# A two-layer transformer block: the shared expert's down projection moved behind the routed experts

## The chip, the cores and the metric

The kernel runs on one core of a Trainium2 chip. The metric is the device time of one execution in microseconds (us); the median of three runs stands for a kernel. The profile is of one execution.

## The reference, cut to what matters

256 tokens of width 1024 go through two layers. Each layer mixes tokens (three kinds of attention, gated and projected), normalizes, and then runs a mixture of experts. Its weights alone are 64 experts of 3 MB a layer, in float32.

```python
def reference(x, c, ...):
    for l in range(2):
        ...                                   # modulation from c
        u = x * (1 + sc1) + sh1
        y = token_mixing(u, ...)              # ends in merged @ w_out
        x = layer_norm(ALPHA * x + (1 + g1) * y, ln1_g[l], ln1_b[l])
        u = x * (1 + sc2) + sh2
        y = moe_ffn(u, ...)
        x = layer_norm(ALPHA * x + (1 + g2) * y, ln2_g[l], ln2_b[l])

def moe_ffn(u, ...):                          # 64 experts in 8 groups, top 8 of 4 groups
    scores = sigmoid(u @ w_router)            # 64 columns
    ...                                       # gates: chosen scores, normalized, times 2.5
    routed = sum over experts e of ((silu(u @ w_gate[e]) * (u @ w_up[e])) * gates[e]) @ w_down[e]
    shared = (silu(u @ ws_gate) * (u @ ws_up)) @ ws_down      # 1024 -> 256 -> 1024
    return routed + shared
```

## The kernel before, in words

Tokens lie in two tiles of 128 (t = 0, 1). Each engine has its own program, written out by hand, and semaphores tie them together. Per layer:

**Token mixing.** mix_in runs 49 units (rotary, token and gate units) of matrix products in an order written as a list; mix_out multiplies by w_out in four quarters of 16 records each (tile 0 left half, tile 0 right half, tile 1 left, tile 1 right), into PSUM banks 4, 6, 5, 7. VectorE's norm takes each quarter as it comes and normalizes tile by tile; GpSimd gives the reciprocal root (rstd), and later multiplies and adds the affine rows of the layer norm (affine, line 549) in place.

**Boundary.** transpose_x turns a normalized tile (8 transposes, line 596); ScalarE and VectorE copy it with the modulation into uT (lines 1064, 1316). shared_head then makes the router and the shared expert's gate in one product of 320 columns per tile (router_and_gate), and the up part in one of 256 (shared_up). VectorE's route (from line 1523) chooses the experts, places (lines 865 to 869) counts each token's place in its expert, u_tokens (line 817) turns uT back into rows, split by u_high and u_low into two parts, and crowding tests whether an expert has more than 64 tokens. That flag decides on every engine between all_tokens and compact; here compact runs. shared_down turns the shared expert's hidden rows and multiplies them by ws_down into banks 4 to 7, ahead of the experts, and every expert then adds to those banks.

**Experts.** compact runs 32 pairs of experts. For pair p a step does, on TensorE: gather half of the tokens of a later four (32 records for two halves at the start), turn the hidden rows of p (line 961), scatter the result of p-1 into banks 4 to 7 (line 973), the down product of p (line 986) and the gate and up product of p+1 (line 950). The last two steps have no gather. choice (line 1640) makes the gather's one-hot matrices.

**Loads.** SP issues nearly all loads in one queue. The ring has six places of 1 MB; items are laid into it in order unless a table names the place, and a load waits until whoever had the place is done with it. Expert pairs have two slots outside the ring; the gate and up weights of pair p+2 are loaded when the gate and up product of p is done (gu_free), its down weights after the down product of p (wd_free). The first expert of the last pair (E - 2) lies in the ring. The shared expert's ws_down (sh_d) has a place in the ring, and ln1 (the affine rows of the second layer norm) another; its reader is done at the next layer's start.

Of the kernel before, what the change touches and what calls it, by code (L numbers as in the profile page):

```python
# [34 lines left out]
def build(nc, x, cT, ada_w, adaT_b, ada_b, w_in, ik_gb, w_br_a, w_br_b, w_br_c, w_out, ln_gb,  # L35
# [66 lines left out]
    N_UNITS = {"br": 1, "ln": 1, "sh_in": 3, "sh_d": 1, "scratch": 1, "expert": 3}  # L102
# [27 lines left out]
    with ExitStack() as ctx:  # L130
# [11 lines left out]
        with ExitStack() as shared:  # L142
# [6 lines left out]
            hbuf = fp32("hbuf", [P, 4 * S])  # L149
            uT = fp32("uT", [P, KD, S])  # L150
            eh = fp32("eh", [P, KF * S])
# [32 lines left out]
        place = sb("place", [P, NT, E])  # L184
# [30 lines left out]
        score = hbuf[:, 0:KALL]  # L215
# [6 lines left out]
        ropetmp = hbuf[:, 512:1024].rearrange("p (a n) -> p a n", a=2)  # L222

        hT = hbuf[:, KF * S:2 * KF * S].rearrange("p (k n) -> p k n", k=KF)
        h_rows = hbuf[:, 0:KF * S]
# [14 lines left out]
        UTOK_BANK, PLACE_BANK, SHARED_T_BANK = (0, 2), 7, 4  # L240
        HEAD_BANK = (4, 6, 5, 7, 0)
# [17 lines left out]
        gbias_landed = sem("gbias_landed")  # L259
        lent_landed = [sem(f"lent_landed{i}") for i in range(3)]  # L260
# [124 lines left out]

        def wait_item(eng, l, item):
            eng.wait_ge(ring_landed[start[(l,) + item]], landed[(l,) + item])
# [21 lines left out]
        def _(sp):  # L409
            def used(item):  # L410
# [16 lines left out]
                elif kind == "sh_in":  # L427
                    sp.wait_ge(sh_gu_done, l + 1)
                elif kind == "sh_d":
                    sp.wait_ge(sh_down, l + 1)  # L430
                elif kind == "expert" or (kind == "scratch" and j == 1):
                    sp.wait_ge(wd_free, NP * (l + 1))
                else:
                    sp.wait_ge(norm_done, 2 * l + 2)

            def load_item(item):
# [28 lines left out]
                elif kind == "sh_d":  # L465
                    sp.dma_start(dst.rearrange("p (k c) -> p k c", k=KF), ws_down[l].rearrange("(k p) c -> p k c", k=KF)).then_inc(s, 16)
# [21 lines left out]
            for l in range(L):  # L488
                end = items.index((l, "ln", 1))
# [9 lines left out]
                load_item(items[at])  # L499
                load_item(items[at + 1])  # L500
# [4 lines left out]
                load_pair(l, 0, E - 4, NP * (l + 1) - 3)  # L505
                load_pair(l, 1, E - 2, NP * (l + 1) - 2, n=1)
# [7 lines left out]
        def _(pool):  # L514
# [27 lines left out]
            def affine(n):  # L542

                wait_item(pool, n // 2, ("ln", 0))
                pool.wait_ge(xT_done, KD * (n + 2))
                rows = ring_ap(n // 2, ("ln", 0)).rearrange("p (m d) -> p m d", m=2)
                for m, op in enumerate((ALU.mult, ALU.add)):
                    for t in range(NT):
                        ins = nc.gpsimd.tensor_tensor(xs[:, t, :], xs[:, t, :], rows[:, m, :], op)
                    if m == 0:  # L550
                        ins.then_inc(half_affine, 1)
                        pool.wait_ge(half_affine, n // 2 + 1)
                ins.then_inc(norm_done, 1)

            for l in range(L):
# [31 lines left out]
        def _(pe):  # L587
# [211 lines left out]
            def mix_out(l):  # L799
# [24 lines left out]
            def router_and_gate(l, t):  # L824
                w = shared_in(l)
                return contract(pb[:, 4 + t, 0:E + F], lambda k: uT[:, k, t * P:(t + 1) * P], lambda k: w[:, k, 0:E + F], KD)

            def shared_up(l, t):
                w = shared_in(l)
                return contract(pb[:, 6 + t, 0:F], lambda k: uT[:, k, t * P:(t + 1) * P], lambda k: w[:, k, E + F:SHW], KD)  # L830
# [40 lines left out]
            def shared_down(l):  # L871
                pe.wait_ge(sh_tok, l + 1)
                h = h_rows.rearrange("p (t f) -> p t f", t=NT)
# [3 lines left out]
                ins.then_inc(sh_turned, 1)  # L877
                pe.wait_ge(sh_h, l + 1)
                wait_item(pe, l, ("sh_d", 0))
                down(ring_ap(l, ("sh_d", 0)).rearrange("p (k c) -> p k c", k=KF), sh_down)  # L880
# [7 lines left out]
            def all_tokens(l):  # L888

                pe.wait_ge(utok_ready[l], NT)  # L890
# [25 lines left out]
                four(E // 4 - 1, last=True)  # L916

            def compact(l):
# [47 lines left out]
                def scatter(n, parity, last=False):  # L966
# [843 lines left out]
```

## Time and profile before

| what | value |
|---|---|
| median of three runs (1731.92 to 1734.26) | 1733.27 us |
| profiled execution, its own time | 1733.55 us |
| span of the profile | 1731.7 us |
| TensorE busy | 1646.9 us (95%) |
| VectorE, ScalarE, GpSimd busy | 757.8, 397.6, 106.6 us |
| moved by DMA | 549.62 MB, 317 GB/s over the span |

The span is what the profiler sees between the first and the last instruction; 1.9 us of the execution's time lie around it. Matrix products overlap in the records, so a group of records is read by its start and its length. A float32 product gives two records for one product. The bracket at a row's end tells how long the engine was idle ahead of it, and what ended that. Layer 0's experts run from about 387 to 865 us, layer 1's from about 1230 to 1708 us.

### The profile page before, as it was taken

How to read it: one execution, taken by the hardware profiler on the slowest of the kernel's cores; microseconds unless marked ns; L12 is line 12 of the kernel's file. 1: busy time of each engine (PE TensorE's matmuls, PEld its weight loads, DVE VectorE, ACT ScalarE, POOL GpSimd, SP SyncE). 2: the span in 40 equal slices, each digit the busy share in tenths (PEclk: the TensorE clock that was granted, in tenths of full speed). 3: DMA queues.
4: the chain of work that ended last, by engine and by line, in shares of the span. 5: the costliest groups of instructions: out<-in, count | busy, mean ns of one | idle time of the engine just before them, and what ended most of it. 6: DMA issues, size and time to landing. Idle time of an engine off the chain costs nothing.

```text
span 1731.7 us, 22231 instructions
## 1 busy us (share of the span) xinstructions
PE 1646.9 (95%) x8264; PEld 986.2 (57%) x8264; DVE 757.8 (44%) x1935; ACT 397.6 (23%) x959; POOL 106.6 (6%) x171
## 2 busy tenths in 40 slices
PE   3999999989999999999979999999999999999994
PEld 3866888654444444444466778884544444444442
DVE  5465666253333333333254535643433333333335
ACT  1455320021111111111125642101111111111110
POOL 0122110020000000000011211001000000000001
PEclk8999999999999999999989999999999999999997
DMA  9664677398999999999447426755899999999990
GB/s 363 246 217 148 242 248 266 125 366 353 421 422 421 422 422 423 422 422 422 187 164 268 170 98 227 257 185 223 340 420 421 422 422 421 422 422 422 422 386 25
DMA packets 127825, 549.62 MB, mean 317 GB/s; under 512 B 7568, under 2 KB 14352, under 8 KB 78608
## 3 DMA queue, kind: packets, MB, share of 16 engines
q1 hardware_dynamic: 102720, 499.14, 71.7%
q10 hardware_dynamic: 24464, 47.52, 7.6%
q0 software_dynamic: 576, 2.10, 0.3%
q8 instruction: 41, 0.67, 0.2%
q14 instruction: 24, 0.20, 0.0%
HBM read 547.69 MB, written 1.05 MB: 317 GB/s over the span
## 4 chain that ended last, share of the span: by engine, by line
PE 91%; DVE 4%; DMA 2%; ACT 2%; issue 1%; ACTq 0%; POOL 0%; SPq 0%; DVEq 0%; POOLq 0%
PE pb L602 38%; PE pb L950 25%; PE pb L986 13%; PE pb L973 7%; DMA ring<-in_ada_w 1%; PE pb L740 1%; PE pb L751 1%; PE pb L961 1%; PE pb L963 1%; PE pb L767 1%; ACT uT L1064 1%; PE pb L618 1%; DMA ring<-in_w_in 1%; DVE xs L1513 1%; PE pb L647 1%
## 5 line engine op out<-in xcount | busy, mean ns | idle before, releaser
L950 PE MATMUL pb<-experts,ring 128*64 128x512 f32 x2016 | 450.4, 592 | 1.8 <-DVE ring L1656 1.8
L602 PE MATMUL pb<-uT,ring 128*128 128x256 f32 x1408 | 323.3, 383 | 3.3 <-DMA ring<-in_w_in 3.3
L950 PEld LDWEIGHTS pb<-experts,ring 128*64 128x64 f32 x2016 | 147.6, 137 | 283.4 <-issue 283.4
L602 PEld LDWEIGHTS pb<-uT,ring 128*128 128x128 f32 x1408 | 266.9, 191 | 44.7 <-DMA ring<-in_w_in 3.7
L986 PE MATMUL pb<-experts,ring 128*64 128x512 f32 x1008 | 233.8, 598 | 0.9 <-ACT ring L1049 0.9
L1665 DVE TENSOR_TENSOR ring<-ring,pb 128x256 f32<-128x256 f32 x64 | 26.9, 421 | 373.1 <-ACT ring L1170 373.1
L1683 DVE SCALAR_TENSOR_TENSOR y_half<-pb,gate_of,y_half 128x512 fp32r<-128x512 f32 x128 | 96.0, 750 | 184.4 <-ACT y_half L1180 184.4
L602 PEld LDWEIGHTS pb<-choose,u_half 128*128 128x128 f32 x1024 | 125.9, 190 | 50.1 <-issue 50.1
L1180 ACT ACTIVATE y_half<-pb,gate_of 128x512 fp32r<-128x512 f32 x128 | 87.9, 687 | 277.7 <-PE pb L986 277.7
L986 PEld LDWEIGHTS pb<-experts,ring 128*64 128x64 f32 x1008 | 67.7, 136 | 128.8 <-issue 127.4
L602 PE MATMUL pb<-choose,u_half 128*128 128x256 f32 x1024 | 138.7, 288 | 0.1
L973 PE MATMUL pb<-y_half,unchoose 128*128 128x512 f32 x512 | 134.2, 403 | 0.9 <-DVE y_half L1683 0.9
L1170 ACT ACTIVATE ring<-pb 128x256 f32<-128x256 f32 x64 | 24.6, 384 | 399.8 <-PE pb L950 399.8
L1299 DVE SCALAR_TENSOR_TENSOR acc<-experts,silu_c,acc 128x512 f32<-128x512 f32 x140 | 106.1, 758 | 4.3
L602 PE MATMUL pb<-ring,uT 128*128 128x512 f32 (+3 forms) x320 | 97.6, 462 | 7.9 <-ACT uT L1064 7.9
L973 PEld LDWEIGHTS pb<-y_half,unchoose 128*128 128x128 f32 x512 | 91.3, 189 | 20.0 <-DVE y_half L1683 1.8
L602 PE MATMUL pb<-experts,ring 128*128 128x256 f32 x384 | 92.2, 383 | 0.0
L1049 ACT COPY ring<-pb 128x256 f32<-128x256 f32 (+1 forms) x128 | 61.4, 480 | 118.5 <-PE pb L602 62.6
L522 POOL TENSOR_TENSOR small<-small,powc 128x1 f32<-128x1 f32 (+1 forms) x10 | 5.8, 582 | 1244.6 <-DVE small L1498 1225.0
L602 PEld LDWEIGHTS pb<-ring,uT 128*128 128x128 f32 x320 | 56.2, 193 | 44.7 <-issue 35.5
L602 PEld LDWEIGHTS pb<-experts,ring 128*128 128x128 f32 x384 | 70.6, 190 | 13.0 <-issue 5.0
L1092 ACT ACTIVATE sg<-pb 128x256 f32<-128x256 f32 x48 | 18.4, 383 | 220.2 <-PE pb L602 220.2
(164 smaller groups left out, 1352.1 us busy)
## 6 DMA issues: line engine op xcount, KB each, us to landing
experts<-in_w_gate SPq DMA_DIRECT2D x62, 2048.0 KB, 11.3
experts<-in_w_up SPq DMA_DIRECT2D x62, 2048.0 KB, 15.8
experts<-in_w_down SPq DMA_DIRECT2D x62, 2048.0 KB, 13.5
ring<-in_w_in SPq DMA_DIRECT2D x26, 2048.0 KB, 10.2
experts<-in_ada_w ACTq DMA_DIRECT2D x20, 2048.0 KB, 10.0
ring<-in_ada_w SPq DMA_DIRECT2D x8, 1024.0 KB, 12.7
ring<-in_w_br_b SPq DMA_DIRECT2D x4, 1024.0 KB, 7.6
ring<-in_w_br_c SPq DMA_DIRECT2D x4, 1024.0 KB, 12.9
```

The lines of the kernel that those rows point to most:

```text
L602: ins = mm(dst, lhs(k), rhs(k), start=(k == 0), stop=(k == n - 1))
L618: ins = mm(pb[:, mod_bank(a), q * KD + k:q * KD + k + 1], acc[:, a % 2, b * P:(b + 1) * P], ones[:, 0:1], start=True, stop=True)
L950: ins = mm(pb[64 * e:64 * e + 64, 2, :], xg[:, k % HALF_K, o:o + CAP], expert(l, slot, e, last)[:, 0:2, k * F:(k + 1) * F], start=(k == 0) ...
L973: ins = mm(pb[:, 4 + 2 * half + t, :], unchoose[:, parity, t * P:(t + 1) * P], y_half[:, part, half * 512:(half + 1) * 512], start=False, ...
L986: ins = mm(pb[64 * e:64 * e + 64, half, :], hgT[:, k, CAP * e:CAP * (e + 1)], expert(l, slot, e, last)[:, 2, k * D + half * 512:k * D + (h ...
L1049: return nc.scalar.copy(dst, src)
L1092: nc.scalar.activation(sg[:, j % 2, :], pb[:, u % 2, 0:S], ACT.Tanh, scale=0.5).then_inc(eg_ready, 1)
L1170: nc.scalar.activation(sig, pb[:, 2, 0:F], ACT.Sigmoid).then_inc(sig_ready[l], 1)
L1180: nc.scalar.mul(y_half[:, 0, half * 512:(half + 1) * 512], pb[:, half, :], gate_of[:, 0:1])\
L1299: ins = v.scalar_tensor_tensor(a, w[:, k, :], silu_c[:, 1, k:k + 1], a, ALU.mult, ALU.add)
L1665: link(v.tensor_tensor(sig, sig, pb[:, 2, 0:F], ALU.mult))
L1683: v.scalar_tensor_tensor(y_half[:, 1, o], pb[:, half, :], gate_of[:, 0:1], y_half[:, 0, o].bitcast(F32), ALU.mult, ALU.subtract).then_inc( ...
```

## The change

The shared down projection leaves the boundary and is done in two halves in the last two steps of the expert loop, where there is no gather; the first scatter now starts the sums in banks 4 to 7. Its hidden rows are turned ahead of the first up product, and ws_down is loaded late, into the first half of slot 1 that the ring's expert leaves free. At the boundary, tile 0's transposes go ahead of the last quarter of mix_out, the router of tile 1 becomes a product of its own of 64 columns, u_tokens comes right behind it, and the shared gate and up parts of tile 1 fill in around places. GpSimd's affine is done tile by tile. VectorE makes u_low, crowding and the first choice ahead of the shared expert's hidden rows, and prepare_turn after them. The ring's places are redone: scratch 0 at 2, scratch 1 at 0, ln1 at 1, the expert at 3 to 5, and the next layer's first load (small) at 2. One more step is written out ahead of the loop, one fewer behind it. Two tiles that shared a buffer get one each, and place gets four more columns.

```diff
-        items += [(l, "wout", 0), (l, "ln", 0), (l, "sh_in", 0), (l, "sh_d", 0),
-                  (l, "ln", 1), (l, "expert", E - 2), (l, "scratch", 0), (l, "scratch", 1)]
+        items += [(l, "wout", 0), (l, "ln", 0), (l, "sh_in", 0),
+                  (l, "scratch", 0), (l, "scratch", 1), (l, "ln", 1), (l, "expert", E - 2)]
...
-        pos = {("gate", 0): 0, ("ln", 1): 4, ("expert", E - 2): 1, ("scratch", 0): 5,
-               ("scratch", 1): 0}\
+        pos = {("small", 0): 2, ("gate", 0): 0, ("scratch", 0): 2, ("scratch", 1): 0, ("ln", 1): 1, ("expert", E - 2): 3}\
...
# SP
-                load_item(items[at])
-                load_item(items[at + 1])
+                load_item((l, "expert", E - 2))
+                load_item((l, "ln", 1))
...
                 load_pair(l, 0, E - 4, NP * (l + 1) - 3)
+                sp.wait_ge(gu_free, NP * (l + 1) - 2)
+                sp.dma_start(shared_wd(), ws_down[l].rearrange("(k p) c -> p k c", k=KF)).then_inc(shd_landed, 16)
                 load_pair(l, 1, E - 2, NP * (l + 1) - 2, n=1)
...
# GpSimd
+            def affine(n, t):
+
+                if t == 0:
+                    wait_item(pool, n // 2, ("ln", 0))
+                pool.wait_ge(xT_done, KD * (n + 1) + KD // 2 * (t + 1))
                 rows = ring_ap(n // 2, ("ln", 0)).rearrange("p (m d) -> p m d", m=2)
...
+                nc.gpsimd.tensor_tensor(xs[:, t, :], xs[:, t, :], rows[:, 0, :], ALU.mult).then_inc(half_affine, 1)
+                pool.wait_ge(half_affine, NT * (n // 2) + t + 1)
+                ins = nc.gpsimd.tensor_tensor(xs[:, t, :], xs[:, t, :], rows[:, 1, :], ALU.add)
...
                     rstd(5 * l + 2 + n, n % 2)
-                    if n == 1:
-                        affine(2 * l)
+                    if n < 2:
+                        affine(2 * l, n)
...
# TensorE
                         if half and t == 0:
                             pe.wait_ge(landed_sem, value)
+                        if half and t:
+                            transpose_x(2 * l + 1, 0)
...
             def shared_head(l):
 
-                transpose_x(2 * l + 1, 0)
                 wait_item(pe, l, ("sh_in", 0))
                 pe.wait_ge(uT_first, 2 * l + 2)
-                router_and_gate(l, 0)
+                shared_mm(l, 0, pb[:, 4, 0:E + F], 0, E + F)
                 transpose_x(2 * l + 1, 1)
+                shared_mm(l, 0, pb[:, 6, 0:F], E + F, SHW)
                 pe.wait_ge(uT_lo, 2 * l + 2)
                 pe.wait_ge(uT_hi, 2 * l + 2)
-                router_and_gate(l, 1).then_inc(router_done, 1)
-                shared_up(l, 0)
-                shared_up(l, 1).then_inc(sh_gu_done, 1)
+                shared_mm(l, 1, pb[:, PLACE_BANK, 0:E], 0, E).then_inc(router_done, 1)
+                u_tokens(l)
+                shared_mm(l, 1, pb[:, 5, 0:F], E, E + F)
                 places(l)
-                u_tokens(l)
-                shared_down(l)
+                shared_mm(l, 1, pb[:, 5, F:2 * F], E + F, SHW).then_inc(sh_gu_done, 1)
...
+            def shared_down(l, half, begin):
+
                 pe.wait_ge(sh_h, l + 1)
...
+                pe.wait_ge(shd_landed, 16 * (l + 1))
+                for t in range(NT):
+                    for k in range(KF):
+                        ins = mm(pb[:, 4 + 2 * half + t, :], shared_hT[:, k, t * P:(t + 1) * P],
+                                 shared_wd()[:, k, half * 512:(half + 1) * 512], start=(begin and k == 0), stop=True,
+                                 skip_group_check=True)
...
                     if first:
                         gather(0, 2, xg0_ready[l], 2)
-                    elif not (last or before_last):
+                    elif last or before_last:
+                        shared_down(l, int(last), False)
+                    else:
                         gather(q % 2, i * 2 + (q // 2 + 2), y_ready[l], i * 8 + 2 * q)
...
                 gather(1, 1, xg0_ready[l], 1)
+                shared_turn(l)
                 up(0, 2, GU0 + 32)
...
# ScalarE
-                nc.scalar.activation(rt[:, 0, :, :], pb[:, 4:6, 0:E], ACT.Tanh, scale=0.5).then_inc(er_ready, 1)
-                nc.scalar.activation(eh[:].rearrange("p (t f) -> p t f", t=NT), pb[:, 4:6, E:E + F], ACT.Sigmoid).then_inc(sh_sig, 1)
...
+                nc.scalar.activation(rt[:, 0, 0, :], pb[:, 4, 0:E], ACT.Tanh, scale=0.5)
+                nc.scalar.activation(rt[:, 0, 1, :], pb[:, PLACE_BANK, 0:E], ACT.Tanh, scale=0.5).then_inc(er_ready, 1)
+                for t in range(NT):
                     act.wait_ge(utok_done[l], t + 1)
...
+                nc.scalar.activation(h[:, 0, :], pb[:, 4, E:E + F], ACT.Sigmoid)
+                act.wait_ge(sh_gu_done, l + 1)
+                nc.scalar.activation(h[:, 1, :], pb[:, 5, 0:F], ACT.Sigmoid).then_inc(sh_sig, 1)
...
# VectorE
+            def shared_h(l):
+
+                h = eh[:].rearrange("p (t f) -> p t f", t=NT)
                 dve.wait_ge(sh_sig, l + 1)
...
+                v.tensor_tensor(h[:, 0, :], h[:, 0, :], pb[:, 4, E:E + F], ALU.mult)
+                link(v.tensor_tensor(h[:, 1, :], h[:, 1, :], pb[:, 5, 0:F], ALU.mult))
+                v.tensor_tensor(h[:, 0, :], h[:, 0, :], pb[:, 6, 0:F], ALU.mult)
+                v.tensor_tensor(h[:, 1, :], h[:, 1, :], pb[:, 5, F:2 * F], ALU.mult).then_inc(sh_tok, 1)
...
                 modulate(2 * l + 1)
+                route(l)
+                u_low(l, 0)
+                u_low(l, 1)
+                crowding(l)
+                choice(l, 0)
+                shared_h(l)
                 if l < L - 1:
                     prepare_turn(2 * l + 2)
-                route(l)
-                shared_silu(l)
-                crowding(l)
-                shared_h(l)
-                u_low(l, 0)
-                u_low(l, 1)
```

## Rows read from the trace of the kernel before

**Rows 1.** Stretches: stretch, each engine's busy time, PE clock, DMA share, GB/s.
```profile
500.00:600.00 100.00, 100.00 (x516) 48.60 (x514) 38.45 (x109) 19.02 (x35) 0.00 (x0) 1.00 1.01 422
```
**Rows 2.** Boundary of layer 0 in order of time: start, length, engine, operation.
```profile
355.97 0.81 DVE L1500 TENSOR_SCALAR xs<-xs,mv,small 128x1024 f32<-128x1024 f32 x1 [0.66 <-POOL small L522]
355.98 4.54 PE L602 MATMUL pb<-ring,uT 128*128 128x320 f32 x16 [2.49 <-ACT uT L1064]
...
361.55 9.38 POOL L549 TENSOR_TENSOR xs<-xs,ring 128x1024 f32<-128x1024 f32 x4 [5.62 <-PE pb L596]
...
362.87 11.45 PE L602 MATMUL pb<-ring,uT 128*128 128x320 f32 x48 [1.47 <-ACT uT L1064]
...
367.76 0.95 DVE L1523 TENSOR_SCALAR rt<-rt 128x128 f32<-128x128 f32 x1 [1.34 <-ACT rt L1229]
368.74 2.41 DVE L1525 TENSOR_TENSOR rt<-rt,rbias 128x64 f32<-128x64 f32 x2
...
373.64 0.36 DVE L1545 TENSOR_TENSOR rt<-rt,gscore 128x64 f32<-128x64 f32 x2
...
375.22 0.43 PE L865 MATMUL pb<-rt,before 128*128 128x64 f32 x2 [0.90 <-DVE rt L1556]
...
376.39 1.92 PE L817 MATMUL pb<-ident,uT 128*128 128x128 f32 x16
...
380.21 7.13 PE L602 MATMUL pb<-ring,hbuf 128*128 128x512 f32 x16 [0.68 <-ACT hbuf L1049]
...
381.10 1.22 DVE L1586 TENSOR_TENSOR u_half<-pb,u_half 128x1024 fp32r<-128x1024 f32 x1 [1.15 <-ACT u_half L1049]
...
382.25 1.39 DVE L1640 TENSOR_SCALAR choose<-slots,place 128x64 fp32r<-128x64 f32 x8
...
387.43 4.15 PE L602 MATMUL pb<-choose,u_half 128*128 128x256 f32 x32
...
392.45 7.09 PE L950 MATMUL pb<-experts,ring 128*64 128x512 f32 x32 [0.88 <-DVE ring L1656]
```
**Rows 3.** The same at layer 1's boundary: first product, first up product.
```profile
1197.66 6.07 PE L602 MATMUL pb<-ring,uT 128*128 128x320 f32 x16 [2.49 <-ACT uT L1064]
...
1235.32 7.09 PE L950 MATMUL pb<-experts,ring 128*64 128x512 f32 x32 [0.88 <-DVE ring L1656]
```
**Rows 4.** Load queue in order of time: issue, length of issue, load.
```profile
376.38 0.43 SPq L469 DMA_DIRECT2D ring<-in_w_down  x1
399.73 0.40 SPq L477 DMA_DIRECT2D experts<-in_w_gate  x1
...
814.04 0.46 SPq L477 DMA_DIRECT2D experts<-in_w_up  x1
...
1219.67 0.43 SPq L469 DMA_DIRECT2D ring<-in_w_down  x1
```
**Rows 5.** Issues around 376, 814 and 1219.7: size, us from issue to landing.
```profile
ring<-in_w_down SPq DMA_DIRECT2D x1, 1024.0 KB, 20.4
...
experts<-in_w_up SPq DMA_DIRECT2D x1, 2048.0 KB, 17.0
...
ring<-in_w_down SPq DMA_DIRECT2D x1, 1024.0 KB, 18.3
```
**Rows 6.** End of layer 0's loop: gate and up product of pair 30, turn behind it.
```profile
836.20 7.04 PE L950 MATMUL pb<-experts,ring 128*64 128x512 f32 x32
...
844.81 0.44 PE L961 MATMUL pb<-ident,ring 128*128 128x128 f32 x2 [1.57 <-DVE ring L1666]
```
**Rows 7.** Start of layer 1 in order of time: first rotary unit, then two more.
```profile
897.89 6.61 PE L602 MATMUL pb<-uT,ring 128*128 128x256 f32 x16 [3.28 <-DMA ring<-in_w_in]
...
904.77 7.07 PE L602 MATMUL pb<-uT,ring 128*128 128x256 f32 x32
```
**Rows 8.** Stretches, as in rows 1: that unit.
```profile
898.00:904.30 6.30, 6.30 (x16) 5.08 (x17) 0.00 (x0) 0.00 (x0) 0.00 (x0) 0.54 0.74 272
```
**Rows 9.** Waits of the load queue: who waited, for whom, us, times, longest.
```profile
SPq L449 <- DVE xs L1513: 21.0, 1, 21.0
```

More of the change, by code:

```diff
@@ L428, in used @@
                     sp.wait_ge(sh_gu_done, l + 1)
-                elif kind == "sh_d":
-                    sp.wait_ge(sh_down, l + 1)
-                elif kind == "expert" or (kind == "scratch" and j == 1):
+                else:
+                    sp.wait_ge(norm_done, 2 * l + 1)
                     sp.wait_ge(wd_free, NP * (l + 1))
-                else:
-                    sp.wait_ge(norm_done, 2 * l + 2)
             def load_item(item):
@@ L488, in _ @@
             for l in range(L):
-                end = items.index((l, "ln", 1))
+                end = items.index((l, "scratch", 0))
                 while at < end:
@@ L877, in shared_down @@
                 ins.then_inc(sh_turned, 1)
+            def shared_down(l, half, begin):
                 pe.wait_ge(sh_h, l + 1)
-                wait_item(pe, l, ("sh_d", 0))
-                down(ring_ap(l, ("sh_d", 0)).rearrange("p (k c) -> p k c", k=KF), sh_down)
+                pe.wait_ge(shd_landed, 16 * (l + 1))
[4 more added lines that the diff above has]
+                                 skip_group_check=True)
+                if half:
+                    ins.then_inc(sh_down, 1)
             def expert(l, slot, e, last):
@@ L916, in all_tokens @@
                 four(E // 4 - 1, last=True)
+                pe.wait_ge(a_yacc[l], E + 1)
+                for half in range(2):
+                    shared_down(l, half, True)
             def compact(l):
@@ L973, in scatter @@
                                 ins = mm(pb[:, 4 + 2 * half + t, :], unchoose[:, parity, t * P:(t + 1) * P],
-                                         y_half[:, part, half * 512:(half + 1) * 512], start=False, stop=True,
+                                         y_half[:, part, half * 512:(half + 1) * 512], start=(begin and part == 0), stop=True,
                                          skip_group_check=True)
@@ L1012, in compact @@
                 gather(1, 1, xg0_ready[l], 1)
+                shared_turn(l)
                 up(0, 2, GU0 + 32)
-                step(0, 0)
+                for q in range(2):
+                    step(0, q)
+                    if q == 0:
+                        pe.wait_ge(sh_h, l + 1)
                 with pe.Fori(0, (NP - 4) // 4) as i:
-                    for q in range(1, 5):
+                    for q in range(2, 6):
                         step(i, q)
-                for p in range(NP - 3, NP):
+                for p in range(NP - 2, NP):
                     step(p // 4, p % 4)
@@ L1181, in step @@
                             .then_inc(y_hi[l], 1)
+                act.wait_ge(norm_done, 2 * l + 1)
                 gathered(0, 0, 1)
                 gathered(0, 1, 3)
-                step(0, 0)
+                shared_turned(l)
+                for q in range(2):
+                    step(0, q)
                 with act.Fori(0, (NP - 4) // 4) as i:
-                    for q in range(1, 5):
+                    for q in range(2, 6):
                         step(i, q)
-                for p in range(NP - 3, NP):
+                for p in range(NP - 2, NP):
                     step(p // 4, p % 4)
@@ L1253, in _ @@
             v.memset(ones[:], 1.0).then_inc(ones_ready, 1)
+            v.memset(place[:, NT * E:NT * E + 4], 0.0)
             dve.wait_ge(silu_exp, 1)
@@ L1599, in column, with choice @@
             def column(a, t, e):
-                return a[:].rearrange("p t e -> p (t e)")[:, bass.ds(e + t * E, 1)]
+                flat = a[:] if a is place else a[:].rearrange("p t e -> p (t e)")
+                return flat[:, bass.ds(e + t * E, 1)]
+            def choice(l, e0):
+                for t in range(NT):
+                    for e in range(4):
+                        ins = v.tensor_scalar(choose[:, t, CAP * e:CAP * (e + 1)], slots[:], column(place, t, e0 + e), None,
+                                              ALU.is_equal)
+                ins.then_inc(choose_ready[l], 1)
             def all_tokens(l):
@@ L1634, in compact @@
                 _, _, sig, h_tok, _, weigh = scratch(l)
-                def choice(e0):
-                    for t in range(NT):
-                        for e in range(4):
-                            ins = v.tensor_scalar(choose[:, t, CAP * e:CAP * (e + 1)], slots[:], column(place, t, e0 + e), None,
-                                                  ALU.is_equal)
-                    ins.then_inc(choose_ready[l], 1)
                 def weights(e0, read):
@@ L1690, in compact @@
                 gathered(0, 1, 4)
-                choice(4)
-                step(0, 0)
-                n0 = link.n
+                choice(l, 4)
+                for q in range(2):
+                    step(0, q)
+                n0 = link.n // 2
                 with dve.Fori(0, (NP - 4) // 4) as i:
                     link.turn = i * (4 * n0)
-                    for q in range(1, 5):
+                    for q in range(2, 6):
                         step(i, q)
-                assert link.n == 5 * n0
-                link.turn, link.n = 0, n0 * (NP - 3)
-                for p in range(NP - 3, NP):
+                assert link.n == 6 * n0
+                link.turn, link.n = 0, n0 * (NP - 2)
+                for p in range(NP - 2, NP):
                     step(p // 4, p % 4)
```

87 lines of the change are left out of this document (35 added, 52 removed).

## The prediction

> **What bounds the kernel now.** I read the stages first. In the expert loop TensorE is busy all the time at the full clock, and the DMA engines move 422 GB/s at a busy share of 1.01 [rows 1]. Both are full, so the question of this case is which of them a shorter way into the loop runs into. Next I read the stretch between token mixing and the first expert pair in order of time [rows 2]: the reader is to see TensorE stop four times (2.49, 1.47, 0.90 and 0.68 us), and the 7.13 us shared down projection stand between the tokens being ready and the first gather. Layer 1 has the same pattern, with a slower first product [rows 3]. Then the loads: in both layers the last load issued ahead of the loop has landed before TensorE frees a buffer, so the stream runs dry once, and from there on it never stops [rows 4, 5]. The ends of the loop have an idle gap [rows 6]. Last, the start of layer 1: a wait for a load of 3.28 us, a product at half clock behind it, and the long wait of the load queue that caused them [rows 7 to 9].
>
> I call a pair's gate-and-up product up(p), p from 0 to 31. All times are those of the profiled execution.
>
> **The way into the loop, layer 0.** The eight transposes of tile 0 (1.04 us, as those of tile 1) move into the last quarter of mix_out; TensorE's work up to there keeps its length and ends at 355.98 - 2.49 = 353.49 [rows 2]. ScalarE's eight copies then lie under the last quarter of mix_out; if that cover were gone, the 2.49 us would come back. What it delays by 1.04 us is the last result of mix_out, and so the normalization of tile 1 (ready at 355.97 + 0.81 + 1.04 = 357.82) and the release of the first expert loads.
> - TensorE from 353.49: router and gate of tile 0 4.54; transposes 1.04 from 358.03 (their input is there at 357.82); the up part of tile 0. The record of 11.45 us holds 832 columns, so 256 columns are 3.52. This now covers the 1.47 wait for tile 1's copies. It ends at 362.59.
> - The router of tile 1 alone, eight products of 64 columns: between 0.88 (by columns) and 1.87 (by the five products of places, 375.22 to 376.39, 0.23 each). I take 1.87, the same shape. Router done at 364.46, where it was 362.87 + 4.40 = 367.27.
> - u_tokens 1.92, gate of tile 1 3.52: 369.90. places 1.17, up of tile 1 3.52: 374.59.
> - VectorE: before, 0.49 from router to route (one Tanh of ScalarE), now two, 0.7: 365.15. route took 367.76 to its end at about 375.2, 7.4 us, and its first two steps ran while GpSimd was inside its four affine passes (361.55 + 9.38): two adds of 64 columns took 2.41 there, and two like them took 0.36 afterwards [rows 2]. The affine of tile 0 now runs before tile 1's transposes and that of tile 1 from 359.1 to about 363.9, ahead of route. I take 2.05 off for the adds and 0.7 for the line before them (0.95 against an estimated 0.25): 4.65, so the choice is made at 369.8. Bounds: 4.65 and 7.4.
> - Then on VectorE: gate weights 1.3 and the crowding test 0.9 (both estimated, nine short operations sized like the 0.36 and 0.95 rows), u_low 2 x 1.22, choice 1.39: 375.85. The gather starts at 375.95, held by VectorE and no longer by TensorE. It was 387.43.
> - The branch on the flag was covered by the shared down projection. VectorE's own reading of it shows no gap (381.10 + 1.22 to 382.25). Cost 0; bound from above the 9 us from flag to gather, kept as part of a rival.
> - Gather 4.15. VectorE now has shared_h (four operations of some 0.42), prepare_turn, weights and a copy, 4.1 us in all, between choice and the release of the second bank, which TensorE reaches after 3.1: 0.9 wait, 0.3 in layer 1, where prepare_turn is absent. The four transposes of shared_turn (about 0.66) fit into the 0.88 that up(0) waits anyway. up(0) starts at 381.9 against 392.45: **10.5 earlier**.
>
> New places in the queues: on GpSimd the rstd of tile 1 now stands behind tile 0's affine (from 353.49 less a quarter of mix_out of some 6.9, half of 9.38 long, so until about 351.4; rstd is wanted at 355.97 + 1.04 - 0.66 = 356.4). On SP the ring's expert waits for the shared products (374.6) and ln1 stands behind it; pairs 0 and 1 keep the stream busy until 353.7 + 2 x 14.91 = 383.5 at least. On ScalarE the second Sigmoid waits for the same, and the first gather's copy stands behind it, wanted at 377. sh_d's early load is gone. None of these is late.
>
> The Trainium skill (SBUF — State Buffer, section "SBUF: two separate sides") says VectorE and GpSimd hold a shared port pair exclusively, for a whole instruction, when VectorE reads two SBUF inputs or runs in a two-port mode. By that rule the slow adds are waits for GpSimd's passes and the 2.75 goes, and against the change it would block one operation of tile 1's normalization behind tile 0's new affine; there VectorE waits for mix_out's last quarter anyway. Were the rule not the cause, both layers would keep 7.4 us and the sum would lose 5.5.
>
> **Layer 1.** TensorE's start is 1197.66 - 2.49 = 1195.17, 841.68 later, so the gather comes at 1217.63 and up(0), without prepare_turn, at 1222.9; it was 1235.32 [rows 3]: **12.4 earlier**. Of the extra, 1.5 is that the first product took 6.07 and not 4.54 after its wait; the wait is gone.
>
> **Does the load stream allow it?** Before, the expert of the ring had landed at 376.38 + 20.4 = 396.8, and the next load was issued at 399.73 [rows 4, 5]. With up(0) 10.5 earlier that issue comes at 389.2, so the stream does not stop. It starts 1.04 later. A pair is 6.29 MB, at 422 GB/s 14.91 us [rows 1]. The weights of up(30) then land at 396.8 + 1.04 + 28 x 14.91 + 9.94 (two thirds of a pair) = 825.3; TensorE wants them at 836.20 - 10.5 = 825.7 [rows 6]. Behind them w_down(30) (4.97) and the new 1 MB of ws_down (2.49) land at 832.7; shared_down's first half wants it at 832.7. In layer 1: 1219.67 + 18.3 gives 1238.0, up(30) lands at 1666.4, is wanted at 1235.32 + 443.75 - 12.4 = 1666.7, and ws_down lands at 1673.9 for 1673.7. So the stream is just met and costs some 0.2. SP's new wait ahead of ws_down (up(29) done) is satisfied long before its turn, and the last half pair behind it has 843 to meet and lands at 837.7.
>
> The Trainium skill (DMA: Bandwidth & Descriptors, section "Where 436 GB/s comes from") puts the limit at 435 GB/s; by it a pair would take an estimated 14.5 us and the loads would never bind. The trace's 422 at a share of 1.01 decides here.
>
> **The moved projection.** 7.13 in one piece; now 3.56 in each of the last two steps, in place of the 1.57 gap in which TensorE waits for the SiLU [rows 6]: 2.0 each, 4.0 a layer, 8.0 in all. Bounds: 1.6 each, if the copies behind turn were late already, and 3.56 if nothing is covered.
>
> **Start of layer 1.** The queue stood 21.0 us for the affine that releases ln1's place before it could load qb [rows 9]. In the new places qb needs only the ring's expert, free when the loop ends, so it lands some 15 us before its use. Gone are 3.28 of waiting and 6.61 - 7.07/2 = 3.08 of a unit at granted clock 0.54, that is 1.2 GHz [rows 7, 8]: 6.4. Bounds: 3.3, if the clock stays low, and 6.4. kb inherits the wait for ln1, but is used four units (14 us) later.
>
> **Sum.** 10.5 + 12.2 - 8.0 + 6.4 = 21.1. The profiled execution took 1733.55 (0.3 above the median of the runs), so 1712.5. Memsets, renamed buffers and the extra PSUM start flags cost nothing: they lie on no waiting engine.
>
> **Rivals.**
> - Route or the branch is not shortened or not hidden: VectorE's chain comes 2.75 later in each layer, 1718.0. For it: the 2.41 and GpSimd's passes only coincide. Against: the 0.36 of like adds.
> - The stream's dry spell is not won back (new load order, shared queues): up(30) lands at 814.04 + 17.0 + 1.04 = 832.1, TensorE gains 4.1, 3.7 after ws_down, and pays 4.0. Only layer 1's start remains, less 0.6: 1727.8. Against: a share of 1.01 in the loop.
> - Slower: the loads already set the pace at the loop's end. Then nothing comes of an earlier start, and each layer pays 1.04 + 2.49 + 4.0; with layer 1's start 1733.55 + 15.1 - 6.4 = 1742.3. It decides from where the weights land when wanted; they land at 831.04 for 836.20, so 28 pairs would have to be 0.18 us slower each.
> - The ring places change nothing, since another wait stands behind the load at layer 1's start: 1718.9.
> - More than forecast, the projection nearly covered and the clock higher in layer 1: 1709.
>
> **Numbers.** Forecast 0.52 (own range 1710.5 to 1715.5), route or branch 0.18, dry spell 0.12, places 0.08, more 0.07, slower 0.03. The range leaves out the dry spell, the slower case and part of the last two: 1708.5 to 1721. No change means within 0.2% (3.5 us), about what a measurement can tell; only mixtures of dry spell and places land there: faster 0.95, same 0.02, slower 0.03.
>
> **What will show it.** Right: gathers at about 376 and 1217.6; the two adds of route at about 0.36; no stop of the DMA between 356 and 838; turn of the last two steps behind 3.5 us of shared_down with no idle; no wait for a load in layer 1's first units. Wrong: TensorE waiting for expert weights over 1 us; a gap between flag and gather; qb still loaded after the affine.

## The result, and the profile of the changed kernel

| kernel | median | range | ratio to before, 95% interval |
|---|---|---|---|
| before, beside it | 1733.76 us | 1731.92 to 1734.54 | |
| after | 1723.57 us | 1723.25 to 1723.95 (4 runs) | 0.994 [0.9927, 0.9953] |

The change gains 10.2 us where 21.1 were forecast, and the time lies outside the range. The span went from 1731.7 to 1722.1 us, 9.6 us, and the trace says where these come from. First layer 0's boundary of the kernel after, in order of time (start, length, engine, line, operation; the bracket is the idle time ahead):

```profile
353.19 4.47 PE L603 MATMUL pb<-ring,uT 128*128 128x320 f32 x16
357.57 1.10 PE L597 MATMUL pb<-ident,xs 128*128 128x128 f32 x8
358.50 5.35 PE L603 MATMUL pb<-ring,uT 128*128 128x256 f32 x32
...
364.52 0.36 DVE L1548 TENSOR_TENSOR rt<-rt,rbias 128x64 f32<-128x64 f32 x2
...
368.95 0.43 PE L863 MATMUL pb<-rt,before 128*128 128x64 f32 x2
...
370.12 3.67 PE L603 MATMUL pb<-ring,uT 128*128 128x256 f32 x16
...
373.21 0.15 DVE L1616 TENSOR_SCALAR flag<-gsum 128x1 int32<-128x1 f32 x1
373.40 1.39 DVE L1628 TENSOR_SCALAR choose<-slots,place 128x64 fp32r<-128x64 f32 x8
...
377.78 0.98 DVE L1671 TENSOR_SCALAR ring<-slots,place,gates 128x64 f32<-128x64 f32 x4 [0.99 <-issue]
...
380.46 5.75 PE L603 MATMUL pb<-choose,u_half 128*128 128x256 f32 x32 [6.67 <-issue]
...
387.09 7.09 PE L961 MATMUL pb<-experts,ring 128*64 128x512 f32 x32 [0.44 <-DVE ring L1677]
```

Set this against [rows 2]. The stops of 2.49, 1.47, 0.90 and 0.68 us are gone, the two adds of the route take 0.36 instead of 2.41, and the choice matrices are done at 373.40 + 1.39 = 374.79. All that the first gather needs is there, and the gather starts at 380.46. "<-issue" means that the profile shows nothing that TensorE waited for. What TensorE does between the last shared product (370.12 + 3.67 = 373.79) and the gather is to read the flag (written by 373.36) and take the branch on it. The same stands in layer 1, where [rows 3] had the up product at 1235.32:

```profile
1158.86 7.13 PE L603 MATMUL pb<-ring,experts 128*128 128x512 f32 x16 [1.39 <-DVE experts L1467]
...
1214.47 6.75 PE L603 MATMUL pb<-choose,u_half 128*128 128x256 f32 x32 [6.58 <-issue]
...
1222.09 7.09 PE L961 MATMUL pb<-experts,ring 128*64 128x512 f32 x32 [0.44 <-DVE ring L1677]
```

In the waits of the whole kernel after (who, for whom, us, times, longest) this is the second entry of TensorE, and there is no entry in which TensorE waits for expert weights:

```profile
PE pb L619 <- DVE acc L1322: 21.2, 3, 13.6
PE pb L603 <- issue: 13.3, 2, 6.7
```

The idle time has a second price. In the stretches around it (busy time of PE, PEld, DVE, ACT, POOL, then the granted clock, the DMA share and GB/s) the clock falls to 0.50, that is 1.2 GHz, and the gather behind it starts at that level:

```profile
374.00:376.00 2.00, 0.00 (x0) 0.00 (x0) 1.97 (x9) 0.21 (x1) 0.00 (x0) 1.00 1.00 418
376.00:378.00 2.00, 0.00 (x0) 0.00 (x0) 0.94 (x6) 0.00 (x0) 0.00 (x0) 0.87 1.05 430
378.00:380.00 2.00, 0.00 (x0) 0.00 (x0) 0.76 (x4) 0.00 (x0) 0.00 (x0) 0.50 0.99 401
380.00:384.00 4.00, 3.54 (x16) 3.57 (x17) 0.00 (x0) 0.59 (x1) 0.00 (x0) 0.50 1.03 426
```

The end of layer 0's loop, against [rows 6]: the shared products stand ahead of the turn, which no longer waits, and from one up product to the next it is 847.17 - 830.83 = 16.34 us, where it was 850.73 - 836.20 = 14.53 before.

```profile
830.83 7.04 PE L961 MATMUL pb<-experts,ring 128*64 128x512 f32 x32
837.79 3.70 PE L883 MATMUL pb<-experts,rt 128*128 128x512 f32 x8
841.33 0.38 PE L972 MATMUL pb<-ident,ring 128*128 128x128 f32 x2
...
847.17 0.59 PE L961 MATMUL pb<-ring 128*64 128x512 f32 x1
```

The start of layer 1, against [rows 7]: neither of these units waits for a load, and the one of 6.61 us at half clock now takes 3.62.

```profile
893.18 3.62 PE L603 MATMUL pb<-uT,ring 128*128 128x256 f32 x16
...
897.07 7.07 PE L603 MATMUL pb<-uT,ring 128*128 128x256 f32 x32
```

From these rows the gain of the profiled executions adds up. The up product of pair 0 comes 392.45 - 387.09 = 5.4 earlier in layer 0. From the start of layer 0's last scatter to layer 1's mix_out it is 1158.86 - 863.64 = 295.2 instead of 1166.57 - 865.38 = 301.2: 6.0. From there to layer 1's first up product it is 63.23 instead of 68.75: 5.5. The shared products cost 4 x 1.81 = 7.3. The sum is 9.6 us, as the spans say. The forecast had 10.5, 6.4, 12.2 and 8.0: the two boundaries fall short, and in both TensorE stands between flag and gather.

### The profile page after: what moved, and what is told of

It reads as the page before. It is cut to its first block, busy times and chain, and to the rows that moved or that the text cites. A ratio compares the mean times of both kernels' runs of the same rounds, so it can differ in the third digit from the quotient of the medians.

```text
span 1722.1 us, 22332 instructions
## 1 busy us (share of the span) xinstructions
PE 1647.3 (96%) x8296; PEld 991.3 (58%) x8296; DVE 751.5 (44%) x1956; ACT 398.6 (23%) x963; POOL 107.7 (6%) x171
## 4 chain that ended last, share of the span: by engine, by line
PE 92%; DVE 4%; DMA 1%; issue 1%; ACT 1%; ACTq 0%; POOL 0%; SPq 0%; DVEq 0%; POOLq 0%
PE pb L603 38%; PE pb L961 26%; PE pb L997 13%; PE pb L984 7%; DMA ring<-in_ada_w 1%; PE pb L741 1%; PE pb L752 1%; PE pb L651 1%; PE pb L883 1%; PE pb L974 1%; PE pb L972 1%; PE pb L768 1%; PE pb L619 1%; PE pb L648 1%; DVE acc L1322 0%
## 5 line engine op out<-in xcount | busy, mean ns | idle before, releaser
L603 PEld LDWEIGHTS pb<-choose,u_half 128*128 128x128 f32 x1024 | 130.1, 196 | 62.7 <-issue 62.7
L603 PE MATMUL pb<-choose,u_half 128*128 128x256 f32 x1024 | 142.8, 294 | 13.3 <-issue 13.3
L603 PE MATMUL pb<-ring,uT 128*128 128x512 f32 (+4 forms) x352 | 98.4, 434 | 0.0
```

The lines of the kernel that those rows point to most:

```text
L603: ins = mm(dst, lhs(k), rhs(k), start=(k == 0), stop=(k == n - 1))
```

## The experiments

Theory A: TensorE's jump from the branch to compact, over the whole code of all_tokens, makes it wait for instructions. Rival B: the read of the flag into a register costs the time. Rival C: any taken jump costs it. Rival D: the fetch is short and only stands behind the weights in the DMA engines.

**fallthrough** turns the branch round, so that the path taken follows it directly.

```diff
-                with pe.If(crowded > 0):
-                    all_tokens(l)
+                with pe.If(crowded < 1):
+                    compact(l)
                 with pe.Else():
-                    compact(l)
+                    all_tokens(l)
```

> The changed kernel, but TensorE's branch is turned round: it tests for not crowded, so that the compact path follows the branch directly and is reached without a jump; the other engines keep theirs. Theory A (the 6.67 us in which TensorE stands idle ahead of the first gather are the jump over the crowded path, whose target has to be fetched): the idle time falls to about 1.2 us, what the choice on VectorE leaves, the gather runs at the full clock (4.15 us instead of 5.75 and 6.75), and the first up product starts 6 to 7 us earlier in each layer. If the load stream allows it all, 1723.6 - 13 = 1710.5; if it caps as forecast (10.2 and 12 us against the kernel before), about 1712 to 1714. Theory B (reading the flag from SBUF into a register is the slow part): idle time and time unchanged, 1723.6. A jump is now taken at the end of the compact path; if it lies on the way to the next layer, up to 7 us come back there.

Measured: 1714.98 us (1713.52 to 1715.19), ratio 0.9891 [0.9874, 0.9907]. The boundary of fallthrough, and its waits for DMA:

```profile
370.21 3.67 PE L603 MATMUL pb<-ring,uT 128*128 128x256 f32 x16
375.04 3.21 PE L603 MATMUL pb<-choose,u_half 128*128 128x256 f32 x24 [1.16 <-DVE choose L1628]
379.50 1.22 PE L603 MATMUL pb<-choose,u_half 128*128 128x256 f32 x8 [1.26 <-DVE ring L1677]
...
381.59 7.09 PE L961 MATMUL pb<-experts,ring 128*64 128x512 f32 x32 [0.44 <-DVE ring L1677]
...
833.50 3.67 PE L883 MATMUL pb<-experts,rt 128*128 128x512 f32 x8 [1.12 <-DMA experts<-in_ws_down]
...
1155.27 7.13 PE L603 MATMUL pb<-ring,experts 128*128 128x512 f32 x16 [1.39 <-DVE experts L1467]
...
1205.46 4.29 PE L603 MATMUL pb<-choose,u_half 128*128 128x256 f32 x32 [1.15 <-DVE choose L1628]
1210.62 7.09 PE L961 MATMUL pb<-experts,ring 128*64 128x512 f32 x32 [0.44 <-DVE ring L1677]
...
1663.70 3.67 PE L883 MATMUL pb<-experts,rt 128*128 128x512 f32 x8 [1.49 <-DMA experts<-in_ws_down]
```

The gather waits 1.16 us, and for VectorE's choice, as the prediction had it. It comes 5.42 earlier in both layers (380.46 to 375.04; counted from mix_out, 55.61 to 50.19). In layer 1 the gather at full clock gives another 2.5 (from its start to the up product 7.62 and 5.16); in layer 0 that is hidden, since the gather waits 1.26 for a copy instead. So the jump had cost 13.4 us at the boundaries: 387.09 - 381.59 = 5.5 up to the first up product of layer 0, and 63.23 - 55.35 = 7.9 from mix_out to that of layer 1. The time falls by only 8.6, since now the loads bind: the shared projection waits 1.12 and 1.49 us for ws_down, and layer 1's loop takes 0.8 us longer up to there (from the first up product 1662.21 - 1210.62 = 451.6 us, in layer 0 450.8; in ln_late, below, 450.8 again), 3.4 in all. Another 0.7 goes at the start of layer 1, 1155.27 - 859.33 = 295.9 us for 295.2: there the transposes of tile 1 took 1.97 us at granted clock 0.50, and 1.25 in the kernel after at 0.82. The jump that is now taken at the end of compact shows no cost: the next product waits 4.95 us for VectorE's normalization, and 4.94 in the kernel after.

**read_only** and **no_read** settle A against B: the flag is still read, but no branch follows; then it isn't read either. TensorE runs compact alone in both.

```diff
                 pe.wait_ge(flag_ready, l + 1)
                 crowded = pe.value_load(flag[0:1, 0:1], min_val=0, max_val=1)
-                with pe.If(crowded > 0):
-                    all_tokens(l)
-                with pe.Else():
-                    compact(l)
+                compact(l)
```

> The changed kernel with TensorE reading the flag as before but not branching on it: the crowded path is left out on TensorE. Theory A (jump): idle time ahead of the gather about 1.2 us, time as with the branch turned round, 1710.5 to 1714. Theory B (reading): idle time stays 6.7 us, 1723.6.

> The changed kernel with TensorE neither waiting for the flag nor reading it nor branching: the crowded path is left out on TensorE. Theory A: as with the reading alone, within 1 us of it. Theory B: only here the 6.7 us of idle time go.

Measured: 1713.53 us (1712.58 to 1714.92), ratio 0.9883 [0.9866, 0.9899], and 1713.0 us (one run). Both gathers wait 1.15 us for the choice (374.92 and 373.87). The read costs nothing that shows: B falls.

**near_jump**, **short_path** and **half_path** keep the jump and shorten what lies under it, to one wait, 36 and 196 of 364 products: A against C.

```diff
                 with pe.If(crowded > 0):
-                    all_tokens(l)
+                    pe.wait_ge(utok_ready[l], NT)
```

> The kernel after, with the crowded path of TensorE's program cut down to one wait; the crowded computation is left out on TensorE, the branch and its order stay, so the jump to the compact path is still taken, but now goes over a few instructions instead of the whole crowded path. If the stall is the fetch of far code: idle before the first gather falls from 6.7 us to 1.2 to 2 us in both layers and the time to about 1715 us, as with the branch turned round (1714.98). If any taken jump costs it: idle stays at 6.7 us and the time at 1723.6 us.

> The kernel after with the crowded path of TensorE cut to 36 of its 364 products (all experts and the shared down projection left out); the jump over it stays. If the stall is there or not by whether the target lies outside what has been fetched: idle before the first gather 1.2 us. If it grows with the distance: about 1.7 us.

> The kernel after with the crowded path of TensorE cut to 196 of its 364 products (the last four experts and the shared down projection left out); the jump over it stays. If the stall is there or not by whether the target lies outside what has been fetched: idle before the first gather 6.7 us, or 1.2 us if 196 products are still inside. If it grows with the distance: about 4 us.

Measured: 1714.45 us (1713.39 to 1715.41), ratio 0.9894 [0.9877, 0.991]; 1714.73 us and 1728.31 us (one run each). First layer 0's gather of near_jump, then of short_path, then of half_path:

```profile
373.97 3.21 PE L603 MATMUL pb<-choose,u_half 128*128 128x256 f32 x24 [1.16 <-DVE choose L1628]
```

```profile
374.68 3.20 PE L603 MATMUL pb<-choose,u_half 128*128 128x256 f32 x24 [1.15 <-DVE choose L1605]
```

```profile
380.86 2.05 PE L603 MATMUL pb<-choose,u_half 128*128 128x256 f32 x8 [7.11 <-issue]
386.64 4.76 PE L603 MATMUL pb<-choose,u_half 128*128 128x256 f32 x24 [3.73 <-issue]
...
1219.99 5.57 PE L603 MATMUL pb<-choose,u_half 128*128 128x256 f32 x32 [6.47 <-issue]
```

A taken jump over little code costs nothing here: C falls. Nor does the stall grow with the distance: 36 products cost nothing, 196 as much as 364. Between 36 and 196 no run was made. half_path also stops a second time, 8 records into layer 0's gather, for 3.73 us, which would explain most of why this kernel is slower than the kernel after. During that stop the DMA moves one more packet of program (queue, packets, MB, share, in 384 to 386 us):

```profile
q8 instruction: 1, 0.02, 3.4%
```

It starts at 384.12 us and takes 1.10, and the gather goes on 1.4 us later. So the second stop looks like the first; no run was made to test that.

**quiet_branch** holds the loads back, so that the DMA engines are dry at the jump: A against D.

```diff
                 load_pair(l, 0, 0)
+                sp.wait_ge(sh_turned, l + 1)
                 load_pair(l, 1, 2)
```

> The kernel after, with SyncE holding back the loads behind the first pair until TensorE has turned the shared product, behind its jump; the DMA engines should then have run dry at the time of the jump (the first pair's 6 MB is through some 15 us after its issue at 353.4 us). If the 6.7 us are a fetch that stands behind the weight stream in the DMA engines: idle before the gather falls to 2 to 3 us, the whole time gets longer for the late loads (12 us and more of stream lost in each layer). If the fetch or the jump takes its time on its own: idle stays at 6 to 7 us with a dry DMA.

Measured: 1746.82 us (one run). Stretches of quiet_branch, columns as above:

```profile
372.00:374.00 2.00, 1.17 (x6) 0.69 (x4) 1.90 (x12) 0.38 (x1) 0.00 (x0) 1.00 0.00 0
374.00:376.00 2.00, 0.00 (x0) 0.00 (x0) 1.91 (x9) 0.00 (x0) 0.00 (x0) 1.00 0.13 20
376.00:378.00 2.00, 0.00 (x0) 0.00 (x0) 1.00 (x5) 0.00 (x0) 0.00 (x0) 0.54 0.00 0
378.00:380.00 2.00, 1.02 (x5) 1.05 (x6) 0.14 (x1) 0.00 (x0) 0.00 (x0) 0.50 0.04 8
```

Its gathers, and the DMA's packets of instructions in 374 to 376 us (queue, packets, MB, share):

```profile
378.98 5.84 PE L604 MATMUL pb<-choose,u_half 128*128 128x256 f32 x32 [5.81 <-issue]
...
q8 instruction: 2, 0.03, 11.6%
q14 instruction: 1, 0.01, 1.3%
...
1224.95 1.41 PE L604 MATMUL pb<-choose,u_half 128*128 128x256 f32 x5 [5.15 <-issue]
```

With dry engines the idle time is still 5.81 and 5.15 us, where it was 6.67 and 6.58: D alone is not the cause. What the DMA moves at that moment is program and nothing else, and queue q8 moves two packets of some 16 KB. How much the weights add can't be read from the idle times alone, since these stops differ in what they fetch. In 376 to 378 us the kernel after moves one packet in q8, and ln_only (below), which keeps the jump and the weight stream, moves two:

```profile
q8 instruction: 1, 0.02, 3.6%
...
q8 instruction: 2, 0.03, 10.2%
```

By the times of these packets each stop falls into three parts (us, layer 0 and layer 1):

| kernel | last product to first packet | q8's packets | from there to the gather | stop |
|---|---|---|---|---|
| after | 3.99 and 3.96 | one: 1.14 and 1.09 | 1.54 and 1.54 | 6.67 and 6.58 |
| ln_only | 3.64 and 3.35 | two: 2.86 and 2.80 | 1.55 and 1.56 | 8.05 and 7.71 |
| quiet_branch, dry | 1.59 and 0.92 | two: 2.40 and 2.56 | 1.82 and 1.67 | 5.81 and 5.15 |

Beside the weights the first packet starts some 2 to 3 us later than with dry engines, so D is a part of the stop, about a third of it; the rest stays with dry engines. Each row is one execution. The trace does not name the engine that q8 serves, and a packet alone is no stop: read_only moves one in 376 to 378 us under its running gather. Why one stop takes one packet and another two is not known.

**before_fallthrough** turns the branch round in the kernel before.

> The kernel before with its branch turned round in the same way (compact path first, no jump to it). If the 7.13 us shared down projection queued ahead of the gather hid the jump there: no change, 1733.8 us within 0.2%, and the gather still due at about 385 to 387 us. If the jump already cost the kernel before 2 us or more in each layer, as the gather at 387.43 us against a choice that was ready earlier would allow: 1729.5 us or less.

Measured: 1732.53 us (1731.37 to 1734.48), ratio 0.9996 [0.9987, 1.0006]: no change. There the gather follows the shared down projection directly, in before_fallthrough as in [rows 2]:

```profile
380.39 7.13 PE L602 MATMUL pb<-ring,hbuf 128*128 128x512 f32 x16 [0.68 <-ACT hbuf L1049]
386.96 4.47 PE L602 MATMUL pb<-choose,u_half 128*128 128x256 f32 x32
```

So the same jump was in the kernel before and cost nothing that the time shows, because 7 us of products were queued ahead of it. They were only just enough: in layer 0 the gather starts 387.43 - 380.21 = 7.22 us behind the start of the shared projection in the kernel before, and 386.96 - 380.39 = 6.57 behind it without the jump. The change moved that cover away.

**ln_only** and **ln_late** move the 1 MB of ln1's loads from ahead of the second pair to behind the last, in the kernel after and in fallthrough.

```diff
                 load_item((l, "expert", E - 2))
-                load_item((l, "ln", 1))
...
                 load_pair(l, 1, E - 2, NP * (l + 1) - 2, n=1)
+                load_item((l, "ln", 1))
```

> The kernel after with its jump left as it is, and the second norm's rows loaded behind the last pair. If the jump alone holds the kernel after and the weight stream has slack behind it: no change, 1723.6 us within 0.2%. If the stream already holds some of it: up to 5 us less, 1718.7 us, as the late load gave with the branch turned round (1714.98 to 1710.07 us).

> The kernel after with the branch turned round (1714.98 us) and the 1 MB of the second norm's rows loaded behind the last pair instead of ahead of the second one. If the weight stream is the bound between the first pair and the shared down projection there, as its waits on w_up and ws_down say: 1 MB at 422 GB/s is 2.5 us in each layer, of which the waits there hold some 1.2 and 2.4 us, so 1711 to 1712 us. If only the fixed time from the issue of ws_down to its landing binds: within 1 us of 1715 us.

Measured: ln_only 1724.05 us (1722.24 to 1726.14), ratio 0.9936 [0.992, 0.9953]: no change against after. ln_late 1710.07 us (1709.85 to 1710.57), ratio 0.9867 [0.9851, 0.9884], 4.4 us under near_jump on the same chip. In ln_late the shared projection follows the up product without a wait:

```profile
824.00 7.04 PE L961 MATMUL pb<-experts,ring 128*64 128x512 f32 x32
830.97 3.70 PE L883 MATMUL pb<-experts,rt 128*128 128x512 f32 x8
834.51 0.38 PE L972 MATMUL pb<-ident,ring 128*128 128x128 f32 x2
```

In ln_only the stops at the jump are longer than in the kernel after, 8.05 and 7.71 us, so its time alone doesn't show that nothing was won. But from the first up product to the shared projection it takes 450.7 us in both layers, as in the kernel after, and waits for no weights in either. So the load stream has slack as long as the jump holds TensorE back, and binds as soon as it doesn't. ln_late is the best version found, 23 us under the kernel before.

**places_alone** puts only the start of layer 1 into the kernel before: ln1 and scratch 0 change places, and all scratch and expert places wait for the end of the experts.

```diff
-        pos = {("gate", 0): 0, ("ln", 1): 4, ("expert", E - 2): 1, ("scratch", 0): 5,
+        pos = {("gate", 0): 0, ("ln", 1): 5, ("expert", E - 2): 1, ("scratch", 0): 4,
...
-                elif kind == "expert" or (kind == "scratch" and j == 1):
-                    sp.wait_ge(wd_free, NP * (l + 1))
...
-                    sp.wait_ge(norm_done, 2 * l + 2)
+                    sp.wait_ge(wd_free, NP * (l + 1))
```

> The kernel before with one part of the change alone: ln1 and scratch 0 change places in the ring (5 and 4), and scratch 0 is free when the experts' last down product is done, so that the second load of layer 1 no longer waits for the affine of the layer norm. Forecast's term: the wait of 3.28 us and the product at half clock go, 6.0 to 6.4 us, about 1727.5. Rival (another wait stands behind it): within 1 us of 1733.5; or only the wait goes and the clock stays low, 1730.3.

Measured: 1728.58 us (1726.34 to 1729.84), ratio 0.9966 [0.9952, 0.998], 5.2 us less. From the last scatter of layer 0 to layer 1's mix_out it is 1162.61 - 867.33 = 295.3 us, where it was 301.2: the term of the sum by itself, 5.9.

**shared_quarter** leaves three of the four products of each half of the shared projection out of ln_late.

```diff
-                for t in range(NT):
-                    for k in range(KF):
+                for t in range(1):
+                    for k in range(1):
                         ins = mm(pb[:, 4 + 2 * half + t, :], shared_hT[:, k, t * P:(t + 1) * P],
```

> The kernel with the branch turned round and the late load (1710.07 us), with three of the four products of the shared down projection left out in each of the last two steps; the shared expert's result is incomplete. If TensorE's products there cost what they stand behind the turn (16.34 against 14.53 us from one up product to the next, 3.6 us in each layer): 1702.9 us. If something else, the weights of the last pair or ws_down, sets the loop's end by then: 1707 us or more.

Measured: 1703.42 us (1702.85 to 1703.7), ratio 0.9821 [0.9804, 0.9837], 6.7 us under ln_late by the medians and 8.0 by the ratios (another chip). In shared_quarter the gap of the kernel before comes back behind the rest, and from one shared product to the next it is 847.20 - 832.67 = 14.53 us, the step of the kernel before, where the kernel after has 16.34:

```profile
832.67 1.13 PE L883 MATMUL pb<-experts,rt 128*128 128x512 f32 x2
834.31 0.44 PE L972 MATMUL pb<-ident,ring 128*128 128x128 f32 x2 [0.51 <-DVE ring L1687]
...
847.20 1.13 PE L883 MATMUL pb<-experts,rt 128*128 128x512 f32 x2
```

No product waits for a load there, so with the loads out of the way the last steps pay for TensorE's own products.

## Why the prediction was wrong

**The step that failed** is the branch: "The branch on the flag was covered by the shared down projection", then "VectorE's own reading of it shows no gap", and "Cost 0". The first was right, as before_fallthrough shows, and it is the reason why the last was not: the change takes the shared down projection away from there. The cost should have been asked for with the cover gone. The trace before couldn't show it, and the reading on VectorE that stood in for it was on an engine with another program; there too the kernel after has a gap at the branch, of 0.99 us with no wait shown. The bound of 9 us from flag to gather was kept, but only within a rival priced at 2.75 a layer, VectorE's chain. The jump costs some 5.5 in each layer, nearly all of it idle time, and 2.5 more in layer 1 through the clock, 13.4 us in all. At the bound, that rival would have stood at up to 1712.5 + 2 x 9 = 1730.5, and a range that reached for it would have held the result.

The Trainium skill (Runtime: NRT & Kernel Launch, section "Instruction fetch mechanics") says that fetching ahead is sequential, in blocks of 16 KiB, and that a taken jump to a target outside what has been fetched has to wait for a DMA of that page. The trace agrees: 6.67 us with the far target, 1.16 with the near one, and one or two packets of that size in each of the stops. The rule spoke against this change and was not weighed.

**Steps that held, by fallthrough.** Up product of pair 0 in layer 0: forecast 10.5 earlier, measured 392.45 - 381.59 = 10.9. In layer 1, 12.4 and 68.75 - 55.35 = 13.4. Within it, the route's adds took 0.36 as forecast, and the choice was made by 374.79 in the kernel after, forecast 375.85. The Trainium skill's rule of the shared port (SBUF — State Buffer, "SBUF: two separate sides") agrees with that: in the kernel after GpSimd's passes end at 363.54 us, ahead of the adds at 364.52. No run moved the passes alone. Start of layer 1: forecast 6.4, measured 6.0 in the kernel after, 5.9 by itself, and 5.3 in fallthrough.

**Terms of another size.** The shared projection in the last steps costs 1.81 a step and not 2.0, 7.3 in all for 8.0. The stream was called just met, at 0.2; with the branch turned round it costs 3.4. In layer 0 ws_down landed at 833.37 us (issued at 817.59, 15.78 on its way) for a want of 832.38, where the forecast was 832.7 for both. Nothing lay between demand and supply there, so an error of one us counted in full, in each layer.

**The sum again**, with what the runs showed: 10.9 + 13.4 - 7.3 + 5.3 - 3.4 = 18.9, and 1733.55 - 18.9 = 1714.7; fallthrough's profiled execution took 1714.87. In the kernel after, the jump takes 13.4 from the boundaries, the stream costs nothing, and layer 1's start gives 6.0: 10.9 + 13.4 - 13.4 - 7.3 + 6.0 = 9.6. Of the rivals, the slower one fell (its point, weights landing when wanted, is reached only with the branch turned round), and so did the dry spell and the ring places.

**What stays open**: how much code has to lie under the jump before it costs, why some stops take one packet and others two, and what TensorE does in the 1.4 to 1.8 us between the last packet and the gather.

## What to carry to other kernels

When a change takes work away from in front of a branch, price the branch with its cover gone: look at the idle time ahead of the first instruction behind it, and where it can't be seen, put the whole way from the flag to that instruction into the range. Let the path that is taken follow the branch directly, so that no jump is needed. A gain on the critical engine is worth only as much as the load stream behind it has slack, so work out both, and move loads that nobody waits for out of its way.

## What the runs showed of the hardware

- A jump over 196 or 364 products kept TensorE idle for 6.5 to 7.1 us in half_path and in the kernel after, and for 8.05 and 7.71 us in ln_only, beside DMA moving 381 to 430 GB/s; for 5.81 and 5.15 us with the DMA engines dry. A jump over 36 products cost nothing that could be seen.
- In these stops at the jump a packet of program of some 16 KB started 3.4 to 4.4 us after TensorE's last product beside the weights, and 0.9 to 1.6 us after it with dry engines; one packet took 1.0 to 1.1 us, two took 2.4 to 2.9, and the gather started 1.5 to 1.8 us after the last.
- In the kernel after, TensorE was idle from 373.79; the granted clock stood at 0.87 over 376 to 378 us and at 0.50 from 378 us on, and the gather behind it took 5.75 and 6.75 us, where at full clock it took 4.29 (layer 1 of fallthrough).
